# Mixer of a macaron transformer block: where TensorE takes the token sums of the hgrn output at the end of a round

## The chip, the cores and the metric

One of the cores of a Trainium2 chip runs the whole kernel. The metric is the device time of one execution in microseconds (us); less is better. Three executions of the kernel before were timed, and one more was profiled.

## The reference

The model is one block: a feed-forward layer at half weight, a mixer, and a second feed-forward layer at half weight, each behind an RMS norm modulated by a vector computed from `c`. There are 1024 tokens of width 1024. The mixer projects the tokens and has two branches. Eight attention heads of width 64 use a forgetting attention (softmax of q·k plus a difference of summed log gates). Four hgrn heads of width 128 use a gated linear recurrence in chunks. What matters here is the end of an hgrn head:

```python
o_h = _hgrn2(heads_k(qh), heads_k(fh), heads_k(ih), lb)
o_h = _rms(o_h, hgrn_out_g.reshape(N_HGRN_HEADS, HGRN_VDIM)).reshape(B, S, D_HGRN)
o_h = o_h * jax.nn.silu(gh)
return jnp.concatenate([o_a, o_h], axis=-1) @ w_out
```

`_rms(x, g)` is `x * rsqrt(mean(x*x) + EPS) * g`, with the mean over the 128 values that one head has for one token. All of it is in float32.

## The kernel before, in words

Tokens lie along the free axis, features on the 128 partitions. A large product runs in three passes of reduced-precision float (`three_pass`, L559 to L561): high by high, high by low and low by high parts. An item of `triples` is one such set of three matmuls with 512 columns; a unit of 16 items makes a [128 features, 1024 tokens] projection in PSUM.

The mixer has four rounds. Round i does the attention of a pair of heads (`attention(i)`) and then hgrn head i (`hgrn(i)`). The program is written out per engine, with semaphores between the engines. Rounds are joined by a hardware loop: `attention(0)`, then three times [`hgrn(i)`, `attention(i + 1)`], then `hgrn(3)` as the last round. The order of the instructions of each engine is that of the code, and the projections of a later step are put by hand between the small steps of the attention and of the hgrn head, to fill TensorE.

End of `hgrn(i)`, not the last round:

- TensorE multiplies out the head's output into PSUM pair 2 (L852, L854) and transposes v for the next attention (`v_turn`, L764).
- ScalarE makes one part of the keys (`k_st`, L1154), squares the output into `dec[:, 1]` (L1233, semaphore `g_osq`), copies v from PSUM (L1162), copies the output with its gain into `mixed` (L1236, semaphore `g_oc`, after which pair 2 is free), and takes the root of the token sums (`rms_root`, L1008).
- VectorE makes the low parts of the keys (L1593, L1594, semaphore `a_lo`), then that of v (L1599), and multiplies `mixed` by the gate (L1732).
- TensorE waits for `g_osq` and for `a_n` (keys normed) and makes the token sums: `token_sums(hgrn_rms, dec[:, 1])`, 8 products of a [128, 128] block of squares with a column of ones, 16 matmul instructions on L574, into PSUM pair 3.

Start of `attention(i + 1)`, with `pending` true: step n of 18 has on TensorE the scores of tile n (`scores`, L706 to L709, into PSUM pair 2; tile 0 waits for `a_lo`, for the loaded gate rows and for `g_oc`), then some items of `triples` (three at n = 0), at n = 0 `turn_back` (L581: eight transposes that bring the inverse norms, spread over 128 rows of `dec[:, 1]`, to PSUM pair 3), and then the transposes of the probabilities of tile n - 1 (L720). ScalarE has at n = 0 the exp of tile 0 (L1081, which needs another function table than the root), then the spread of the inverse norms (`rms_spread`, L1014), then the high part of a weight unit (L1068). VectorE has at n = 0 the row maximum (L1503), the inverse of the row sums and the scaling (L1509, L1511), the inverse of the roots (`rms_inverse`, L1358), and the low part of the weight unit (L1495); at n = 1 `mix_hgrn_out` (L1577) multiplies `mixed` by the norms. The scores of tile n wait for the exp of tile n - 1.

SyncE loads raw weight units from HBM when VectorE has finished with the raw buffer.

Of the kernel before, what the change touches and what calls it, by code (L numbers as in the profile page):

```python
# [35 lines left out]
def build(nc, x, c, w_ada, b_ada, g_norm1, ffn1_w_in, ffn1_w_out, g_norm_mix, w_in_mix, b_fgate,  # L36
# [51 lines left out]
    with ctx:  # L88
# [78 lines left out]
        dec = ov("dec", [P, 2, S], F32, 56)  # L167
# [122 lines left out]
        a_n = sem("qk_normed")  # L290
# [40 lines left out]
        g_osq = sem("hgrn_out_squared")  # L331
# [14 lines left out]
        hgrn_rms = InverseRms("hgrn_out_rms", P, 1, 3)  # L346
# [209 lines left out]
        def _(pe):  # L556
# [14 lines left out]
            def token_sums(r, squares):  # L571

                for t in range(TT):
                    last = pe.matmul(pair(r.p_)[:, t * r.blocks:(t + 1) * r.blocks], squares[:, t * P:(t + 1) * P],  # L574
                                     block_ones[:, 0:P:HD] if r.blocks == 2 else ones[:, 0:1], start=True, stop=True)
                last.then_inc(r.summed, 1)

            def turn_back(r, spread, turn):
                pe.wait_ge(r.spread, turn)
                for t in range(TT):  # L580
                    last = pe.transpose(pair(r.p_)[:, t * P:(t + 1) * P], spread[:, t * P:(t + 1) * P], ident[:, :])  # L581
                last.then_inc(r.turned, 1)
# [95 lines left out]
            def triples(n, slot, p_, t0, t1, free):  # L678

                if t0 == 0:  # L680
                    pe.wait_ge(s_unitLo, U_MIX + n + 1)
                for t in range(t0, t1):
                    hf, k = t // KD, t % KD
                    if k == 0:
                        free(hf)
                    cs = slice(hf * BANK, (hf + 1) * BANK)
                    last = three_pass(ps[:, p_, hf], w_hi[slot][:, k], w_lo[slot][:, k],
                                      h_hi[:, k, cs], h_lo[:, k, cs], k == 0, k == KD - 1)
                    if k == KD - 1:
                        last.then_inc(m_half, 1)  # L690
# [47 lines left out]
            def attention(i, pending):  # L738


                n0 = 4 + PER_I * i
                free = [lambda hf: pe.wait_ge(a_g, 2 * i + 2),
                        lambda hf: pe.wait_ge(m_copied, 2 + 10 * i + 1 + hf),
                        lambda hf: pe.wait_ge(m_copied, 2 + 10 * i + 3 + hf),
                        lambda hf: pe.wait_ge(m_copied, 2 + 10 * i + 5 + hf)]
                fill = [0, 3] + [5 + 3 * n for n in range(6)] + [23 + 3*n for n in range(8)] + [46, 49, 48 + I_BESIDE]
                for n in range(2 * TT + 2):
                    if n < 2 * TT:
                        scores(i, n)

                    for t in range(fill[n], fill[n + 1]):
                        unit = t // 16
                        triples(n0 + unit, unit % 2, 0, t % 16, t % 16 + 1, free[unit])
                    if n == 0 and pending:
                        turn_back(hgrn_rms, dec[:, 1], i)
                    if n >= 3 and n % 2 == 1:
                        pv(i, (n - 3) // 2)
                    if 1 <= n <= 2 * TT:
                        turn_probs(i, n - 1)
# [20 lines left out]
            def hgrn(i, last_round):  # L780

                n0 = 4 + PER_I * i
                unit_i = lambda t0, t1: triples(n0 + 3, 1, 0, t0, t1, lambda hf: pe.wait_ge(m_copied, 2 + 10 * i + 5 + hf))

                def unit_q(t0, t1):
                    if not last_round:
                        triples(n0 + 4, 0, 1, t0, t1, lambda hf: pe.wait_ge(t_lo, 2 * TT * (i + 1)))

                def unit_k(t0, t1):
                    if not last_round:  # L790
                        triples(n0 + 5, 1, 0, t0, t1, lambda hf: pe.wait_ge(m_copied, 2 + 10 * i + 7 + hf))

                def unit_v(t0, t1):
                    if not last_round:
                        triples(n0 + 6, 0, 1, t0, t1, lambda hf: pe.wait_ge(a_g, 2 * i + 3))
                unit_i(I_BESIDE, 8)
                pe.wait_ge(g_kdT, i + 1)
                pe.wait_ge(t_O, TT * (i + 1))
                turn(kd_cols, g_kdP)
                unit_i(8, 16)  # L800
                level(i, 0)
                unit_q(0, 8)
                pe.wait_ge(m_copied, 2 + 10 * i + 8)
                pe.wait_ge(g_kd, i + 1)
                turn(stage, g_iT)
                level(i, 1)
                unit_q(8, 16)
                pe.wait_ge(g_v, i + 1)
                for t in range(TT):
                    last = pe.matmul(pair(3)[:, t * P:(t + 1) * P], kk[:, t * P:(t + 1) * P], qh[:, t * P:(t + 1) * P],  # L810
                                     start=True, stop=True)
                last.then_inc(g_diag, 1)
                level(i, 2)
                unit_k(0, 8)
                if last_round:
                    w_out_part(0, 0, 3)
                pe.wait_ge(g_diagC, i + 1)
                for t in range(TT - 1):
                    last = pe.matmul(pair(3)[:, t * P:(t + 1) * P], kd[:, t], v_tok[:, t], start=True, stop=True)
                last.then_inc(g_dS, 1)  # L820
                level(i, 3)
                unit_k(8, 16)
                if last_round:
                    w_out_part(1, 0, 2)
                else:
                    pe.wait_ge(g_state, 7 * (i + 1))
                    qk_sum_next(i, 0)
                level(i, 4)
                if last_round:
                    w_out_part(1, 2, 3)  # L830
                unit_v(0, 8)
                if not last_round:
                    turn_back(qk_rms, stage, 2 * i + 3)
                    qk_sum_next(i, 1)
                level(i, 5)
                if last_round:
                    pe.wait_ge(g_state, 7 * NG)
                    pe.wait_ge(n_add, PAIRS)
                    token_sums(attn_rms, osq_sum)
                unit_v(8, 14)  # L840
                level(i, 6)
                if not last_round:
                    turn_back(k_rms, k_stage, 2 * i + 4)
                else:
                    turn_back(attn_rms, orstd, 1)
                unit_v(14, 16)
                pe.wait_ge(g_state, 7 * (i + 1))
                pe.wait_ge(g_qb, i + 1)
                pe.wait_ge(l_cp, 7 * (i + 1))
                for t in range(TT):  # L850
                    dst = pair(2)[:, t * P:(t + 1) * P]
                    last = pe.matmul(dst, v_tok[:, t], A[:, t], start=True, stop=t == 0)  # L852
                    if t:
                        last = pe.matmul(dst, state[:, t], qb[:, t * P:(t + 1) * P], start=False, stop=True)  # L854
                last.then_inc(g_o, 1)
                if not last_round:
                    v_turn(i + 1)
                else:
                    w_out_part(0, 3, KD - 1)
                    pe.wait_ge(n_t, PAIRS)  # L860
                pe.wait_ge(g_osq, i + 1)
                if not last_round:
                    pe.wait_ge(a_n, 2 * i + 4)
                token_sums(hgrn_rms, dec[:, 1])
                if last_round:
                    w_out_part(1, 3, KD - 1)
                    turn_back(hgrn_rms, dec[:, 1], NG)
                    pe.wait_ge(g_oc, NG)
                    w_out_part(2, 0, KD - 1)

            def w_out_part(d, n0, n1):

                if n0 == 0:
                    pe.wait_ge(s_unitLo, U_MIX + N_MIX_IN + d + 1)
                for n in range(n0, n1):
                    k = W_OUT_ORDER[n]
                    if d <= 1:
                        pe.wait_ge(m_lo, n + 1)
                    for hf in range(HALVES):
                        cs = slice(hf * BANK, (hf + 1) * BANK)  # L880
                        last = three_pass(ps[:, d % 4, hf], w_hi[d % 4][:, k], w_lo[d % 4][:, k],
                                          h_hi[:, k, cs], h_lo[:, k, cs], n == 0, n == KD - 1)
                    if n == KD - 1:
                        last.then_inc(p_done, 1)
# [982 lines left out]
```

## Time and profile before

| | us |
|---|---|
| median of three runs | 2304.47 |
| lowest and highest | 2303.02, 2307.39 |
| the profiled execution, its time | 2303.41 |
| its span, first to last instruction | 2301.7 |
| TensorE busy (matmuls) | 2188.3 |
| VectorE busy | 1078.2 |
| ScalarE busy | 649.8 |
| mean granted TensorE clock | 0.978 of full speed |

Times in the rows are counted from the start of the span. PE is TensorE's matmuls, PEld its weight loads, ACT ScalarE, DVE VectorE, POOL GpSimd. A matmul's duration includes its way through the array, so successive ones overlap. The granted clock has two levels, 1.2 and 2.4 GHz; 1.00 is the upper one all the time. In a timeline row the bracket at its end is how long the engine sat idle before it, and what ended that. The three places that the change touches are near 1020, 1178 and 1335 us.

### The profile page before, as it was taken

How to read it: one execution, taken by the hardware profiler on the slowest of the kernel's cores; microseconds unless marked ns; L12 is line 12 of the kernel's file. 1: busy time of each engine (PE TensorE's matmuls, PEld its weight loads, DVE VectorE, ACT ScalarE, POOL GpSimd, SP SyncE). 2: the span in 40 equal slices, each digit the busy share in tenths (PEclk: the TensorE clock that was granted, in tenths of full speed). 3: DMA queues.
4: the chain of work that ended last, by engine and by line, in shares of the span. 5: the costliest groups of instructions: out<-in, count | busy, mean ns of one | idle time of the engine just before them, and what ended most of it. 6: DMA issues, size and time to landing. Idle time of an engine off the chain costs nothing.

```text
span 2301.7 us, 25853 instructions
## 1 busy us (share of the span) xinstructions
PE 2188.3 (95%) x10561; PEld 1828.7 (79%) x10561; DVE 1078.2 (47%) x1181; ACT 649.8 (28%) x799; POOL 99.0 (4%) x163
## 2 busy tenths in 40 slices
PE   5999999999999898998998998998999999999998
PEld 4788888888888677787877877887888888888887
DVE  6644444433232755666566567635323333333324
ACT  5211111111110345455455456313211111111102
POOL 6000000000000000000000000000000000000000
PEclk7999999999999899999999999898999999999999
DMA  8334432311111201110100111212111111101102
GB/s 329 130 100 128 128 101 92 108 55 29 54 55 46 92 14 29 29 28 19 30 19 21 28 28 34 95 37 64 55 55 55 53 39 55 45 28 55 55 28 73
DMA packets 157571, 145.02 MB, mean 63 GB/s; under 512 B 4532, under 2 KB 140844, under 8 KB 156844
## 3 DMA queue, kind: packets, MB, share of 16 engines
q1 hardware_dynamic: 131956, 78.18, 11.5%
q0 software_dynamic: 17024, 61.09, 7.6%
q10 hardware_dynamic: 8504, 4.47, 0.7%
q8 instruction: 70, 1.15, 0.2%
q14 instruction: 17, 0.14, 0.0%
HBM read 135.07 MB, written 8.65 MB: 62 GB/s over the span
## 4 chain that ended last, share of the span: by engine, by line
PE 83%; DVE 7%; ACT 5%; issue 3%; DMA 1%; ACTq 0%; DVEq 0%; SPq 0%
PE ps L559 25%; PE ps L561 25%; PE ps L560 25%; PE ps L772 1%; PE ps L720 1%; PE ps L574 1%; DVE neg_max L1503 1%; PE ps L567 1%; DMA ada_ring<-in_w_ada_dram 1%; ACT probs L1081 1%; DVE ada_acc L1390 1%; PE ps L706 1%; DMA ada_first<-in_w_ada_dram 0%; PE ps L709 0%; ACT L1081 0%
## 5 line engine op out<-in xcount | busy, mean ns | idle before, releaser
L559 PE MATMUL ps<-h_hi,w_hi 128*128 128x512 f32 x2000 | 792.7, 396 | 18.9 <-DVE h_lo L1370 12.3
L561 PE MATMUL ps<-h_hi,w_lo 128*128 128x512 f32 x2000 | 785.4, 393 | 0.0
L560 PE MATMUL ps<-h_lo,w_hi 128*128 128x512 f32 x2000 | 784.8, 392 | 0.0
L559 PEld LDWEIGHTS ps<-h_hi,w_hi 128*128 128x128 f32 x2000 | 379.6, 190 | 96.6 <-issue 17.2
L561 PEld LDWEIGHTS ps<-h_hi,w_lo 128*128 128x128 f32 x2000 | 379.1, 190 | 81.2
L560 PEld LDWEIGHTS ps<-h_lo,w_hi 128*128 128x128 f32 x2000 | 379.8, 190 | 76.1
L1446 DVE SCALAR_TENSOR_TENSOR xT<-ps,gate,xT 128x1024 f32<-128x1024 f32 x176 | 223.6, 1282 | 181.5 <-PE ps L561 181.5
L559 PE MATMUL ps<-act_hi,w_hi 128*128 128x512 f32 x704 | 274.3, 390 | 0.0
L561 PE MATMUL ps<-act_hi,w_lo 128*128 128x512 f32 x704 | 273.9, 389 | 0.0
L560 PE MATMUL ps<-act_lo,w_hi 128*128 128x512 f32 x704 | 273.9, 389 | 0.0
L1437 DVE TENSOR_TENSOR gated<-ps,gated 128x1024 f32<-128x1024 f32 x44 | 53.9, 1225 | 450.2 <-ACT gated L993 450.2
L993 ACT ACTIVATE gated<-ps 128x1024 f32<-128x1024 f32 x44 | 45.3, 1029 | 557.3 <-PE ps L561 557.3
L986 ACT ACTIVATE w_hi<-raw 128x1024 fp32r<-128x1024 f32 x40 | 42.4, 1061 | 518.1 <-DMA raw<-in_ffn_w_out_dram 303.6
L561 PEld LDWEIGHTS ps<-act_hi,w_lo 128*128 128x128 f32 x704 | 132.1, 188 | 27.5
L560 PEld LDWEIGHTS ps<-act_lo,w_hi 128*128 128x128 f32 x704 | 132.2, 188 | 27.3
L559 PEld LDWEIGHTS ps<-act_hi,w_hi 128*128 128x128 f32 x704 | 132.2, 188 | 27.3
L1431 DVE TENSOR_TENSOR w_lo<-raw,w_hi 128x1024 fp32r<-128x1024 f32 x40 | 48.9, 1222 | 129.3 <-ACT w_hi L986 129.3
L1422 DVE TENSOR_TENSOR w_lo<-raw,w_hi 128x1024 fp32r<-128x1024 f32 x88 | 103.6, 1218 | 0.4 <-ACT w_hi L969 0.3
L969 ACT ACTIVATE w_hi<-raw 128x1024 fp32r<-128x1024 f32 x88 | 87.8, 1044 | 8.0 <-DMA raw<-in_ffn_w_in_dram 8.0
L1390 DVE SCALAR_TENSOR_TENSOR ada_acc<-ada_ring,c_silu,ada_acc 128x1024 f32<-128x1024 f32 x42 | 53.9, 1284 | 67.6 <-DMA ada_ring<-in_w_ada_dram 66.7
L1081 ACT ACTIVATE probs<-ps,neg_max 128x128 f32<-128x128 f32 (+3 forms) x64 | 47.5, 742 | 112.4 <-DVE neg_max L1503 112.0
L1439 DVE TENSOR_TENSOR act_lo<-gated,act_hi 128x1024 fp32r<-128x1024 f32 x44 | 53.9, 1226 | 49.6 <-ACT act_hi L997 49.6
(229 smaller groups left out, 1959.7 us busy)
## 6 DMA issues: line engine op xcount, KB each, us to landing
raw<-in_ffn_w_in_dram SPq DMA_DIRECT2D x88, 512.0 KB, 4.5
ada_ring<-in_w_ada_dram POOLq DMA_DIRECT2D x48, 512.0 KB, 5.4
raw<-in_ffn_w_out_dram POOLq DMA_DIRECT2D x42, 512.0 KB, 4.5
raw<-in_w_in_mix_dram SPq DMA_DIRECT2D x29, 512.0 KB, 3.9
ada_first<-in_w_ada_dram POOLq DMA_DIRECT2D x8, 1024.0 KB, 9.5
x_rows<-in_x_dram SPq DMA_DIRECT2D x4, 1024.0 KB, 10.6
ada_second<-in_w_ada_dram POOLq DMA_DIRECT2D x4, 1024.0 KB, 15.1
x_spill<-xT SPq DMA_DIRECT2D x1, 4096.0 KB, 11.1
```

The source lines that it names most:

```text
L559: pe.matmul(dst, whi, mhi, start=start, stop=False)
L560: pe.matmul(dst, whi, mlo, start=False, stop=False)
L561: return pe.matmul(dst, wlo, mhi, start=False, stop=stop)
L969: act.activation(w_hi[2 * s + i], raw[:, i], ACT.Copy).then_inc(s_unitHi, 1)
L993: act.activation(gated[:, :], pair(2 * s), ACT.Silu).then_inc(f.silu, 1)
L1081: act.activation(probs[:, n % 2, 0:L], pair(2)[:, 0:L], ACT.Exp, bias=neg_max[:, n % 2:n % 2 + 1], accum_out=row_sum[:, n % 2:n % 2 + 1]). ...
L1390: dve.scalar_tensor_tensor(acc, src, c_silu[:, k:k + 1], acc, ALU.mult, ALU.add).then_inc(s_adaA, 1)
L1422: dve.tensor_tensor(w_lo[2 * s + i], raw[:, i], w_hi[2 * s + i].bitcast(F32), ALU.subtract).then_inc(s_unitLo, 1)
L1431: dve.tensor_tensor(w2_lo[:, s], raw2[:, :], w2_hi[:, s].bitcast(F32), ALU.subtract).then_inc(f.w2_lo, 1)
L1437: dve.tensor_tensor(gated[:, :], pair(2 * s + 1), gated[:, :], ALU.mult).then_inc(f.act, 1)
L1439: dve.tensor_tensor(act_lo[parity][:, s], gated[:, :], act_hi[parity][:, s].bitcast(F32), ALU.subtract).then_inc(f.act_lo, 1)
L1446: dve.scalar_tensor_tensor(xT[:, d], pair(down_pair(f, g, d)), gate[:, f.gate, d:d + 1], xT[:, d], ALU.mult, ALU.add).then_inc(f.x, 1)
```

## The change

In the rounds that are not the last, the two waits and the token sums of the hgrn output's squares leave the end of `hgrn(i)` and stand behind the scores of tile 0 of `attention(i + 1)` and ahead of its first `triples`. In the last round they stay where they were. ScalarE's and VectorE's programs are unchanged.

```diff
@@ attention(i, pending), TensorE @@
                 for n in range(2 * TT + 2):
                     if n < 2 * TT:
                         scores(i, n)
-
+                    if n == 0 and pending:
+                        pe.wait_ge(g_osq, i)
+                        pe.wait_ge(a_n, 2 * i + 2)
+                        token_sums(hgrn_rms, dec[:, 1])
                     for t in range(fill[n], fill[n + 1]):
                         unit = t // 16
                         triples(n0 + unit, unit % 2, 0, t % 16, t % 16 + 1, free[unit])
@@ hgrn(i, last_round), TensorE @@
                 else:
                     w_out_part(0, 3, KD - 1)
                     pe.wait_ge(n_t, PAIRS)
-                pe.wait_ge(g_osq, i + 1)
-                if not last_round:
-                    pe.wait_ge(a_n, 2 * i + 4)
-                token_sums(hgrn_rms, dec[:, 1])
                 if last_round:
+                    pe.wait_ge(g_osq, i + 1)
+                    token_sums(hgrn_rms, dec[:, 1])
                     w_out_part(1, 3, KD - 1)
                     turn_back(hgrn_rms, dec[:, 1], NG)
                     pe.wait_ge(g_oc, NG)
```

## Rows read from the trace of the kernel before

**Rows 1.** The page: engines' busy time, and the chain by engine.
```profile
PE 2188.3 (95%) x10561; PEld 1828.7 (79%) x10561; DVE 1078.2 (47%) x1181; ACT 649.8 (28%) x799; POOL 99.0 (4%) x163
...
PE 83%; DVE 7%; ACT 5%; issue 3%; DMA 1%; ACTq 0%; DVEq 0%; SPq 0%
```

**Rows 2.** Timeline, round 0, TensorE: start, duration, engine, line, out<-in [idle before <-releaser].
```profile
1015.93 1.04 PE L764 MATMUL ps<-ident,v_cols 128*128 128x128 f32 x8
...
1018.29 1.95 PE L574 MATMUL ps<-ones,dec 128*128 128x1 f32 x16 [1.32 <-ACT dec L1233]
...
1020.43 0.30 PE L706 MATMUL ps<-k_st,q_st 128*128 128x128 f32 x1 [0.20 <-ACT mixed L1236]
...
1020.75 0.45 PE L559 MATMUL ps<-h_hi,w_hi 128*128 128x512 f32 x1
...
1022.63 0.39 PE L561 MATMUL ps<-h_hi,w_lo 128*128 128x512 f32 x1
...
1024.15 1.09 PE L581 MATMUL ps<-ident,dec 128*128 128x128 f32 x8 [1.13 <-ACT dec L1014]
...
1025.00 0.36 PE L706 MATMUL ps<-k_st,q_st 128*128 128x256 f32 x1
```

**Rows 3.** Timeline, round 0, ScalarE.
```profile
1019.17 1.11 ACT L1236 ACTIVATE mixed<-ps,cols 128x1024 f32 x1
...
1020.27 0.27 ACT L1008 ACTIVATE rms<-ps,eps_col 128x8 f32<-128x8 f32 x1
...
1020.56 1.28 ACT L1081 ACT_TABLE_LOAD   x1
...
1021.92 0.37 ACT L1081 ACTIVATE probs<-ps,neg_max 128x128 f32<-128x128 f32 x1
...
1023.04 1.05 ACT L1014 ACTIVATE dec<-rms 128x1024 f32<-128x1024 f32 x1 [0.66 <-DVE rms L1358]
```

**Rows 4.** Timeline, round 0, VectorE.
```profile
1018.36 0.68 DVE L1594 CAST k_st<-k_st 64x1024 fp32r<-64x1024 f32 x1
...
1021.60 0.28 DVE L1503 TENSOR_REDUCE neg_max<-ps 128x1 f32<-128x128 f32 x1
...
1022.81 0.20 DVE L1358 RECIPROCAL rms<-rms 128x8 f32<-128x8 f32 x1
```

**Rows 5.** Timeline of TensorE elsewhere: sixteen sums, and first scores, after idle times.
```profile
792.59 2.66 PE L574 MATMUL ps<-ones,sq_sum 128*128 128x1 f32 x16 [3.84 <-DVE sq_sum L1354]
...
832.66 1.84 PE L574 MATMUL ps<-block_ones,stage 128*128 128x2 f32 x16
...
851.72 3.58 PE L574 MATMUL ps<-block_ones,stage 128*128 128x2 f32 x16 [5.25 <-ACT stage L1141]
...
868.25 0.30 PE L706 MATMUL ps<-k_st,q_st 128*128 128x128 f32 x1 [3.12 <-issue]
...
1556.04 3.57 PE L574 MATMUL ps<-ones,sq_sum 128*128 128x1 f32 x16 [3.72 <-DVE sq_sum L1354]
```

**Rows 6.** Waits of TensorE from 943 to 1520 us: total, times, longest.
```profile
PE ps L706 <- ACT probs L1081: 19.7, 24, 1.6
```

**Rows 7.** Timeline, ScalarE, a weight unit converted in the second attention.
```profile
1047.81 1.07 ACT L1068 ACTIVATE w_hi<-raw 128x1024 fp32r<-128x1024 f32 x1
```

**Rows 8.** Stretches: length, busy time of PE, PEld, DVE, ACT, POOL; granted clock; DMA.
```profile
1177.70:1182.90 5.20, 4.81 (x20) 3.71 (x21) 2.52 (x7) 3.88 (x6) 0.00 (x0) 0.67 0.00 0
1334.50:1339.10 4.60, 3.42 (x20) 2.74 (x21) 2.02 (x6) 3.84 (x6) 0.00 (x0) 1.00 0.00 0
...
868.20:872.30 4.10, 4.05 (x13) 3.24 (x13) 1.97 (x4) 1.40 (x3) 0.00 (x0) 0.58 0.01 2
```

**Rows 9.** Timeline, round 1, TensorE.
```profile
1177.73 0.30 PE L706 MATMUL ps<-k_st,q_st 128*128 128x128 f32 x1 [0.20 <-ACT mixed L1236]
...
1181.46 1.70 PE L581 MATMUL ps<-ident,dec 128*128 128x128 f32 x8 [0.36 <-ACT dec L1014]
1182.92 0.36 PE L706 MATMUL ps<-k_st,q_st 128*128 128x256 f32 x1
```

## The prediction

> **What bounds the kernel now.** I read the page first. TensorE works 95% of the span and holds 83% of the chain that ended last [rows 1], so the time falls or rises only where TensorE starts earlier or later. I then read the timeline at the end of the first round, engine by engine, as the edit touches just these microseconds, three times in the kernel.
>
> TensorE [rows 2]: the v transposes end at 1015.93 + 1.04 = 1016.97, TensorE idles, the sixteen small matmuls of the token sums run from 1018.29 to 1020.24, and the first scores start at 1020.43. After them come nine large matmuls from 1020.75, an idle of 1.13 us, the transposes of `turn_back` at 1024.15 and the second scores at 1025.00.
>
> What ended each wait? The scores write the PSUM pair that ScalarE reads in L1236. This ends at 1019.17 + 1.11 = 1020.28 [rows 3], and the scores' row gives this as their releaser. The keys' last piece on VectorE had ended at 1018.36 + 0.68 = 1019.04 [rows 4]. So the sums, over at 1020.24, lie wholly inside a wait that TensorE has anyway. This is the first thing to see: both releasers end within 0.04 us, so taking the sums away leaves the scores waiting for the other.
>
> The second thing is ScalarE's order [rows 3]: L1236, root of the token sums (L1008, 1020.27), loading of the exp table (1020.56, 1.28 us), exp of the first scores (1021.92), then, after VectorE's reciprocal at 1022.81 [rows 4], the spread (1023.04), which releases `turn_back`. Row max ends at 1021.60 + 0.28 = 1021.88, table load at 1021.84: exp has no slack against either. The root stands ahead of exp in program order and the edit doesn't touch ScalarE.
>
> **The change, part by part.** No instruction is added or removed and no DMA is issued by the moved step. The two waits (squares written, keys normed) move along. Both were satisfied before 1018.29, where the sums ran [rows 2], so behind the scores they cost nothing; their cover is the wait for L1236, and if that went they would still be over by 1018.3.
>
> *Removed ahead of the scores:* 1.95 us of sums. The scores still wait for L1236, so the gain is bounded by 1020.43 - 1020.28 = 0.15 us a round, and below by 0. I take 0: the gap of a semaphore would remain. Nothing upstream moves, since ScalarE's square and gain copy come from the output product ahead.
>
> *Added behind the scores:* the sums start where the first large matmul did, at 1020.75. At full clock sixteen such matmuls behind other work take 1.84 us, as at 832.66 [rows 5]. They end at 1022.59. In the kernel before the root starts 0.03 us after the sums' end (1020.24 to 1020.27), so it starts at 1022.62: 2.35 us later than 1020.27. Behind it the table load, exp, reciprocal, spread and `turn_back` keep their distances, 1024.15 - 1020.27 = 3.88 us, because each is released by the one before or stands next in its queue. The nine large matmuls take 1022.63 + 0.39 - 1020.75 = 2.27 us [rows 2]; they would end at about 1024.9 and `turn_back` start at 1026.50. TensorE's idle of 1.13 us grows to about 1.6. So the round loses 2.35 us, more than the sums' own duration.
>
> *Who waits for it:* the second scores stand behind `turn_back`. All later waits of TensorE in the attention are on the exp of its own previous scores (19.7 us in 24 waits over the rounds [rows 6]), so they shift with it and absorb nothing. Vector work queued behind the reciprocal (`mix_hgrn_out`, the low parts of weights) shifts as well. The weight conversion of the third unit is at 1047.81 with no wait printed [rows 7], and its load is issued by SyncE when VectorE frees the raw buffer. That shifts along with its user. I take absorption as 0; its bounds are 0 and the full 2.35 us.
>
> *The clock.* Here is the choice that sizes the forecast. In the kernel before the idle of 1.32 us, the sums and the scores alternate [rows 2]. After the edit TensorE does nothing from 1016.97 to 1020.43, 3.46 us at a stretch, then only scores and sums until the large matmuls. What follows such an idle in this trace [rows 5]? After 3.84 us the same sums took 2.66 us, after 5.25 us 3.58, after 3.72 us 3.57. After 3.12 us the first scores of the first attention ran at full speed, and the clock was at 0.58 over that stretch [rows 8], that is at 1.2 GHz for most of it. Even the shorter idle of round 1 had the low clock behind the scores: 0.67 granted [rows 8], and `turn_back` took 1.70 us instead of 1.09 [rows 9]. From first to second scores that round took 1182.92 - 1177.73 = 5.19 us, against 4.57 in round 0 [rows 2, 9], so that 0.62 us is paid already once. After an idle of 3 to 5 us there is no case at full clock. I therefore price the sums at the low clock: wholly (3.58) they end at 1024.33 and the round loses 4.09 us; partly (2.66) 1023.41 and 3.17 us. Bounds per round are 2.35 (full clock throughout) and 4.09 + 0.61 = 4.70 (low also over `turn_back`).
>
> The Trainium skill, page "TensorE: Matmul & The Clock Gate", section on HAM oscillation, says that a long gap between matmul bursts puts TensorE back to its half clock; the idles of [rows 5] agree. Its Part 1 warns that which matmuls come out slow changes from run to run and should not be fitted; no single profile can show that. By the rule alone each round would be of the slow kind, and by the warning the mix of whole and partial is open.
>
> *The sum.* Two rounds wholly and one partly at the low clock, less what round 1 pays already: 2 x 4.09 + 3.17 - 0.62 = 10.7 us. The last round's sums stay where they were, and cost nothing new. The profiled execution took 2303.41 us (span 2301.7), so it becomes 2314.1. That execution was 1.06 us under the median 2304.47; on the median I get 2315.2, and say 2315.
>
> **The rivals.** A, *full clock*: the same chain, but the sums run at 2.4 GHz, as in rounds 0 and 2 before (granted clock 1.00 in round 2 [rows 8]). 3 x 2.35 = 7.05, less 0.62 if round 1's low clock goes too: 6.4 to 7.1 us, about 2311. For it: the low clock met one of three short idles only. Against it: all idles over 3 us in [rows 5] had it.
>
> B, *not slower*: the sums fill the idle ahead of `turn_back`. Place: ScalarE's queue at the first exp. It decides if exp starts by about 1021.92 in spite of the late root, with the root squeezed in behind it. Then TensorE pays only 1.84 - 1.13 = 0.71 us a round, 2.1 us in all, about 2306.6, and an earlier start of the scores (up to 0.15 us) takes some back. For it: the idle is there and the exp doesn't need the root's data. Against it: in all three rounds the rows stand in program order, and a table load lies between the two.
>
> C, *the scores come much earlier*: if L1236 were not their last wait they could start at 1019.04 instead of 1020.43, 1.39 us sooner, and with the full-clock sums the root would be 2.35 - 1.39 = 0.96 us late: 2.9 us in all, about 2307. The code makes them wait for this read of their PSUM pair, so this is nearly excluded.
>
> The Trainium skill, same page, section on the architectural detail, says that ScalarE's queue is strictly first in, first out. By that B is impossible; without it, B stays a small chance, since the trace shows only that nothing overtook.
>
> **How the numbers follow.** Forecast with low clock 0.69, A 0.17, B 0.08, C 0.02, and 0.04 for something dearer or for low clocks elsewhere that vanish. Differences of under 0.2%, 4.6 us, cannot be told from none; the line is 2309.1. The forecast and A lie above it, A's lower end close (3 x 2.35 - 0.62 - 3 x 0.15 = 6.0, or 2309.4 on the profiled time), B and C within it. Faster needs both a gain at the scores and a vanished low clock: 0.03. Same: B, C and the bottom of A, 0.11. Slower: 0.86. The range goes from A's bottom, a little under for partial absorption, 2308.5, to 3 x 4.70 = 14.1 on the median, 2318.6, plus the spread of runs: 2319.
>
> **What would show it.** Scores still start some 3.4 us after the v transposes, released by L1236. The sums take 2.6 to 3.6 us behind them, the root's row shows a wait for L574 of 2.3 to 4.1 us, which is absent now, and exp starts 0.08 us after its table load instead of behind the row max. The wait of `turn_back` for the spread grows from 1.13 us where the large matmuls run at full clock, and is near nothing where they are slow. The granted clock falls below 1 in all three rounds. The forecast is wrong in size if the sums take 1.84 us there (A), and in kind if exp precedes the root (B) or the scores start before 1020 (C), or if the second half of the attention wins the delay back.

## The result and the profile after

| | before | changed |
|---|---|---|
| first comparison, median (us) | 2304.78 | 2312.64 |
| second comparison (run `after_again`), median | 2303.27 | 2314.58 |
| profiled execution, its time | 2303.41 | 2312.07 |
| its span | 2301.7 | 2310.3 |
| TensorE busy | 2188.3 | 2195.0 |
| mean granted TensorE clock | 0.978 | 0.974 |

The changed kernel is slower by 7.9 us in the first comparison, ratio 1.004 (95% interval 1.0026 to 1.0054), and by 11.3 us in the second, 1.0045 (1.0032 to 1.0059). The forecast was 2315 us with a range of 2308.5 to 2319. One of the eight executions of the changed kernel in the first comparison took 2517.27 us at a mean granted clock of 0.829: the ratio leaves it out, and the median without it is 2312.28. Lines of the changed kernel have numbers up to three higher: L767 was L764, L1009 was L1008, L1082 was L1081, L1237 was L1236.

Timeline of TensorE in the changed kernel, round 0, the counterpart of [rows 2]:

```profile
1018.58 0.30 PE L706 MATMUL ps<-k_st,q_st 128*128 128x128 f32 x1 [3.46 <-ACT mixed L1237]
1018.72 0.23 PE L708 MATMUL ps<-causal_bf,ident_bf 128*128 128x128 bf16 x1
1018.76 0.30 PE L709 MATMUL ps<-k_aug,q_aug 68*128 68x128 f32 x1
1018.91 2.04 PE L574 MATMUL ps<-ones,dec 128*128 128x1 f32 x16
1020.81 0.77 PE L559 MATMUL ps<-h_hi,w_hi 128*128 128x512 f32 x1
...
1024.17 0.39 PE L561 MATMUL ps<-h_hi,w_lo 128*128 128x512 f32 x1
1024.80 1.09 PE L581 MATMUL ps<-ident,dec 128*128 128x128 f32 x8 [0.24 <-ACT dec L1015]
1025.65 0.36 PE L706 MATMUL ps<-k_st,q_st 128*128 128x256 f32 x1
```

The first scores still wait for L1237, now through an idle of 3.46 us. From them to `turn_back` it is 1024.80 - 1018.58 = 6.22 us, against 3.72 before [rows 2]. ScalarE at the same place, the counterpart of [rows 3]:

```profile
1017.32 1.11 ACT L1237 ACTIVATE mixed<-ps,cols 128x1024 f32 x1
1020.99 0.27 ACT L1009 ACTIVATE rms<-ps,eps_col 128x8 f32<-128x8 f32 x1 [2.55 <-PE ps L574]
1021.27 1.28 ACT L1082 ACT_TABLE_LOAD   x1
1022.57 0.37 ACT L1082 ACTIVATE probs<-ps,neg_max 128x128 f32<-128x128 f32 x1
```

The root, which had no wait before, waits 2.55 us for the sums, and table load and exp stand behind it. The row maximum is ready at 1019.75 + 0.28 = 1020.03, in VectorE's timeline of the same stretch:

```profile
1019.75 0.28 DVE L1504 TENSOR_REDUCE neg_max<-ps 128x1 f32<-128x128 f32 x1
1023.06 0.16 DVE L1510 RECIPROCAL row_inv<-row_sum 128x1 f32<-128x1 f32 x1 [3.02 <-ACT probs L1082]
```

So exp starts 2.54 us after its input. Rounds 1 and 2, TensorE (the counterpart of [rows 9]):

```profile
1178.88 0.44 PE L706 MATMUL ps<-k_st,q_st 128*128 128x128 f32 x1 [3.46 <-ACT mixed L1237]
...
1179.47 3.51 PE L574 MATMUL ps<-ones,dec 128*128 128x1 f32 x16
1182.85 0.77 PE L559 MATMUL ps<-h_hi,w_hi 128*128 128x512 f32 x1
...
1188.11 0.36 PE L706 MATMUL ps<-k_st,q_st 128*128 128x256 f32 x1
...
1341.04 0.30 PE L706 MATMUL ps<-k_st,q_st 128*128 128x128 f32 x1 [3.47 <-ACT mixed L1237]
...
1341.36 3.51 PE L574 MATMUL ps<-ones,dec 128*128 128x1 f32 x16
...
1349.57 0.36 PE L706 MATMUL ps<-k_st,q_st 128*128 128x256 f32 x1
```

The granted clock over the three stretches from first to second scores, and over round 1's idle (columns as in [rows 8]):

```profile
1018.60:1025.60 7.00, 6.76 (x35) 5.66 (x36) 1.99 (x5) 3.92 (x6) 0.00 (x0) 0.76 0.00 0
1175.40:1178.90 3.50, 0.04 (x2) 0.05 (x1) 3.45 (x4) 3.29 (x4) 0.00 (x0) 0.80 0.56 148
1178.90:1188.10 9.20, 9.20 (x36) 8.01 (x37) 2.34 (x7) 4.01 (x6) 0.00 (x0) 0.52 0.00 0
1341.00:1349.60 8.60, 8.49 (x37) 7.40 (x37) 2.05 (x6) 4.00 (x6) 0.00 (x0) 0.60 0.00 0
```

From first to second scores the three rounds take 7.07, 9.23 and 8.53 us, together 24.83, against 4.57 + 5.19 + 4.57 = 14.33 before: 10.5 us more at the three places. The span grew by 8.6. The other 1.9 us came back elsewhere: the first place is reached 1.85 us sooner (1018.58 for 1020.43), where no instruction differs, and from the third place to the end it takes 1.85 us less, with 1.8 us more between the places. No run shows where such shifts come from. Over the 82 executions of the kernel before in the later comparisons the time goes with the mean granted clock (correlation -0.91; 2298.14 us at 0.979, 2313.43 us at 0.970), so low clocks elsewhere in the kernel are the likely source.

What held `turn_back` at the changed places? The root's chain did, but TensorE's own queue was nearly as long. In round 1 the nine large matmuls ran at the low clock up to the very start of `turn_back`, and the spread ended 0.06 us before it, at 1185.72 + 1.05 = 1186.77:

```profile
1186.40 0.63 PE L561 MATMUL ps<-h_hi,w_lo 128*128 128x512 f32 x1
1186.83 1.52 PE L581 MATMUL ps<-ident,dec 128*128 128x128 f32 x8
```

```profile
1185.72 1.05 ACT L1015 ACTIVATE dec<-rms 128x1024 f32<-128x1024 f32 x1 [0.66 <-DVE rms L1359]
```

In round 2 it is much the same (last large matmul over at 1348.65, spread at 1348.67, `turn_back` at 1348.72), and in round 0 TensorE was idle for 0.24 us. An estimate from these rows: at the clock that these rounds had, an early root alone would have won no more than 0.4 us in any of them.

### The profile page after: what moved, and what is told of

Same layout as the page of the kernel before. It is cut to its first block, busy times and chain, and to the rows that moved or that the text cites. A ratio compares the mean times of both kernels' runs of the same rounds, so it can differ in the third digit from the quotient of the medians.

```text
span 2310.3 us, 25853 instructions
## 1 busy us (share of the span) xinstructions
PE 2195.0 (95%) x10561; PEld 1834.5 (79%) x10561; DVE 1077.7 (47%) x1181; ACT 649.3 (28%) x799; POOL 99.1 (4%) x163
## 3 DMA queue, kind: packets, MB, share of 16 engines
q1 hardware_dynamic: 131956, 78.18, 11.5%
## 4 chain that ended last, share of the span: by engine, by line
PE 84%; DVE 6%; ACT 5%; issue 2%; DMA 1%; ACTq 0%; SPq 0%; DVEq 0%
PE ps L559 26%; PE ps L561 25%; PE ps L560 25%; PE ps L775 2%; PE ps L574 1%; PE ps L720 1%; DVE neg_max L1504 1%; PE ps L567 1%; DMA ada_ring<-in_w_ada_dram 1%; ACT probs L1082 1%; PE ps L706 1%; DVE ada_acc L1391 1%; ACT L1082 1%; PE ps L581 0%; PE ps L709 0%
## 5 line engine op out<-in xcount | busy, mean ns | idle before, releaser
L1082 ACT ACTIVATE probs<-ps,neg_max 128x128 f32<-128x128 f32 (+3 forms) x64 | 47.4, 741 | 112.2 <-DVE neg_max L1504 112.0
```

Of the source, the lines that this page charges most:

```text
L1082: act.activation(probs[:, n % 2, 0:L], pair(2)[:, 0:L], ACT.Exp, bias=neg_max[:, n % 2:n % 2 + 1], accum_out=row_sum[:, n % 2:n % 2 + 1]). ...
```

## The experiments

**Time on TensorE, or the root?** The first try, e1, put light work behind the scores and left the real sums ahead:

```diff
 # kernel before, attention(i, pending), TensorE
                         scores(i, n)
+                    if n == 0 and pending:
+                        for t in range(TT):   # unused result
+                            pe.matmul(ps[:, 3, 1, 16 + t:17 + t], ident[:, :], ones[:, 0:1],
+                                      start=True, stop=True)
```

> The kernel before, with sixteen more small matmuls of the same shape as the sums (identity by a column of ones, result unused) behind the first scores of attentions 1 to 3; the real sums stay ahead of the scores, so the root isn't late. My theory (the change costs by holding the root, which holds the exp): TensorE's idle of 1.13 us ahead of turn_back absorbs most of the 1.84 us, 0.71 us a round remains, about +2 us in all (2306.5 to 2307), and exp still starts about 1.5 us after the first scores. Rival (the sums' own time on TensorE is what costs): 1.84 us a round, +5.5 us (2310).

Measured: 2316.1 us, 1.0053 (1.0039 to 1.0067). Both expectations fail: 11.5 us over the kernel before, where 2 and 5.5 were expected. In its profile the granted clock was 0.69, 0.69 and 0.77 over the 3.5 us ahead of the first scores, and 0.52 to 0.54 behind them; the added sums took 3.51 us each time. First to second scores took 8.81, 8.82 and 9.09 us, with the exp still soon: in round 1 scores at 1179.86, and then, on ScalarE,

```profile
1180.04 0.27 ACT L1018 ACTIVATE rms<-ps,eps_col 128x8 f32<-128x8 f32 x1 [1.01 <-PE ps L574]
1180.33 1.28 ACT L1091 ACT_TABLE_LOAD   x1
1181.62 0.37 ACT L1091 ACTIVATE probs<-ps,neg_max 128x128 f32<-128x128 f32 x1
```

In this profile the low clock was there before the added work: the real sums, which the edit leaves alone, took 2.98, 2.97 and 2.71 us instead of 1.95. Slow matmuls then bounded the place, with no wait ahead of `turn_back`, here in round 1:

```profile
1187.40 0.63 PE L561 MATMUL ps<-h_hi,w_lo 128*128 128x512 f32 x1
1187.82 1.10 PE L589 MATMUL ps<-ident,dec 128*128 128x128 f32 x8
```

So this run can't separate the two theories at full clock. At the low clock it says something: with the root early its places took 8.8 to 9.1 us, as long as rounds 1 and 2 of the changed kernel (9.23 and 8.53) with the root late. The separation needs heavy work, and identical work in both arms. In the next pair, e8 and e9, eight large matmuls stand behind the scores; in e9 their last one gives the root's signal in place of the last sum:

```diff
 # kernel before, attention(i, pending), TensorE
                         scores(i, n)
+                    if n == 0 and pending:
+                        for m in range(8):
+                            last = pe.matmul(ps[:, 3, 1], h_hi[:, 0, 0:P], h_hi[:, 0, 0:BANK],
+                                             start=True, stop=True)
+                        last.then_inc(hgrn_rms.summed, 1)      # e9 only; the sums' own signal
+                                                               # is then left out in rounds 0 to 2
```

> The kernel before, with eight large matmuls (512 columns, result unused, 1.82 us at full clock) behind the first scores of attentions 1 to 3; the sums and their signal to the root stay ahead of the scores. TensorE gets the same extra time behind the scores as in the changed kernel, but heavy work and no late root. My theory: exp starts 1.5 us after the first scores, turn_back is bounded by the large matmuls, first to second scores 5.3 us, 0.7 us a round, +2 us (2306.5 to 2307). Rival (time on TensorE behind the scores is what costs): 1.8 us a round, +5.5 us.

> The same instructions as e8, only that in rounds 0 to 2 the root's signal comes from the last of the eight large matmuls instead of the last sum. My theory: the root starts about 2.35 us later than in the kernel before, exp about 3.9 us after the first scores, turn_back has an idle of 1.6 us ahead of it, first to second scores 6.9 us at full clock, 1.6 us a round over e8, that is 4.5 to 5 us over e8 and +7 us over the kernel before (2311). Rival (the root's place doesn't matter, TensorE's work does): the same time as e8 within 1 us.

Measured in one comparison: e8 2305.87 us, 1.0006 (0.9992 to 1.0021), no difference that can be told from before; e9 2314.69 us, 1.004 (1.0025 to 1.0054). The same instructions, only the place of one signal: 8.8 us. The clock doesn't explain it: over the twelve executions of each the mean granted clock was 0.976 and 0.975. Thereby it is shown that a root which is late by eight large matmuls costs this much by itself. It isn't shown that the changed kernel would lose its delay with an early root, since there the sums add light work as well (e1 above and e6 below). Where e8 ran at full clock its round came out as expected, `turn_back` released by nothing but TensorE's own queue and 1024.85 - 1019.81 = 5.04 us between the scores:

```profile
1019.81 0.30 PE L714 MATMUL ps<-k_st,q_st 128*128 128x128 f32 x1 [0.20 <-ACT mixed L1247]
...
1020.13 2.04 PE L760 MATMUL ps<-h_hi 128*128 128x512 f32 x8
...
1024.06 1.04 PE L589 MATMUL ps<-ident,dec 128*128 128x128 f32 x8
1024.85 0.36 PE L714 MATMUL ps<-k_st,q_st 128*128 128x256 f32 x1
```

In its other two places the granted clock was 0.67 and 0.61, and they took 7.33 and 7.92 us. The three places together are then 6.0 us longer than before, and the span of the same execution only 2.2 us (2303.9 for 2301.7), so the length of the places is not the time of the kernel.

The size of e9 over e8 was expected at half. Its profile is of its slowest execution, 2321.39 us: its three places all fell into the low clock (0.73, 0.73, 0.72 granted) and took 9.02 us each, with the eight large matmuls at 3.72 instead of 2.04 us and the root behind them. Even so `turn_back` stood waiting for the spread for 1.35 to 1.49 us in each round, as here in round 1:

```profile
1193.88 1.09 PE L590 MATMUL ps<-ident,dec 128*128 128x128 f32 x8 [1.43 <-ACT dec L1027]
```

**The clock.** Two edits, e2 and e7, fill the idle ahead of the first scores in the changed kernel, one with heavy and one with light work:

```diff
 # changed kernel, end of hgrn(i), TensorE, not the last round
                     v_turn(i + 1)
+                    pe.wait_ge(a_n, 2 * i + 4)
+                    extra_large(12)                      # e2: 12 matmuls of 512 columns, unused
+                    pe.wait_ge(g_osq, i + 1)             # e7 instead: sixteen small ones
+                    extra_sums(dec[:, 1])
```

> The changed kernel, with twelve large matmuls (512 columns, result unused, about 2.7 us) in TensorE's idle ahead of the first scores of attentions 1 to 3. My theory (full clock price 2.35 us a round, the rest of the loss is the low clock brought by the idle): the granted clock stays 1.00 over the three sites, the sums take 1.84 us, the distance from first to second scores is 6.9 us in each, and the time is 2310 to 2312, a little under the changed kernel. Rival (the low clock doesn't depend on this idle): sums of 3.5 us and distances of 8.5 us or more stay in two of the three rounds, time as the changed kernel or above.

> The changed kernel, with sixteen small matmuls over the same squares (result unused) also at the old place, so that TensorE's idle is 1.3 us as before but nothing large runs in it. If idleness alone lowers the clock: three sites at 1.00 and 6.9 us from first to second scores, time as e2. If the clock asks for heavier work than the sums are: low clock in at least two of the three sites, 7.0 to 9.2 us, time as the changed kernel, about 2312.5. I hold the second the likelier, 0.6.

Measured: e2 2310.52 us, 1.0026 (1.0014 to 1.0038); e7 2317.78 us, 1.0059 (1.0042 to 1.0077). e2's three places took 7.07, 6.91 and 6.91 us. All three were expected at full clock, and two of them were so throughout:

```profile
1020.50:1027.60 7.10, 6.81 (x36) 5.75 (x37) 2.01 (x6) 3.95 (x6) 0.00 (x0) 0.76 0.00 0
1178.30:1185.20 6.90, 5.22 (x36) 4.50 (x37) 1.99 (x5) 3.95 (x6) 0.00 (x0) 1.00 0.00 0
1339.60:1346.50 6.90, 5.21 (x35) 4.50 (x36) 2.03 (x6) 3.92 (x6) 0.00 (x0) 1.00 0.00 0
```

6.91 us is what the step by step sum for full clock gave (6.9), and there the wait ahead of `turn_back` stands open, in round 2 on TensorE:

```profile
1339.95 1.89 PE L574 MATMUL ps<-ones,dec 128*128 128x1 f32 x16
...
1343.64 0.40 PE L561 MATMUL ps<-h_hi,w_lo 128*128 128x512 f32 x1
1345.69 1.09 PE L589 MATMUL ps<-ident,dec 128*128 128x128 f32 x8 [1.66 <-ACT dec L1025]
```

The forecast was an idle of 1.6 us. e7 has an idle of 1.41 us, nearly that of the kernel before, but its places had 0.60, 0.54 and 0.53 granted and took 8.11, 8.87 and 9.13 us. So the long idle isn't needed: a stretch that held only short idles and small matmuls was followed by the low clock too, in all three places of this profile. Over all executions the mean granted clock was 0.971 in e7 and 0.976 in e2, against 0.975 in the kernel before and 0.972 in the changed kernel (run `after_again`). The Trainium skill, page "TensorE: Matmul & The Clock Gate", section on HAM oscillation, speaks of idle gaps. The changed kernel agrees, with 0.76, 0.52 and 0.60 granted over the places behind its idles of 3.46 us, and in e7 small matmuls in the gap didn't help.

**Root and exp.** In e6 ScalarE's step on the sums goes behind the exp, on top of e2. A square root there would need its table back, so a scaled copy takes its place, and the square root of the hgrn norm is left out in these rounds:

```diff
 # e2, ScalarE, end of hgrn(i)
-                rms_root(hgrn_rms, i + 1)
                 if last_round:
+                    rms_root(hgrn_rms, i + 1)
 # e2, ScalarE, attention, n == 0, behind exp_tile(i, 0)
+                        act.wait_ge(hgrn_rms.summed, i)
+                        act.activation(rms[:, 0:TT], pair(3)[:, 0:TT], ACT.Identity,
+                                       bias=eps_col[:, 0:1], scale=1.0 / P).then_inc(hgrn_rms.root, 1)
                         rms_spread(hgrn_rms, dec[:, 1], i)
```

> As e2, and in rounds 0 to 2 ScalarE's step on the token sums stands behind the first exp and is a scaled copy with bias in place of the square root, so that neither it nor a second table load is ahead of the exp; the square root of the hgrn norm is left out in these rounds. My theory (the cost is the root in exp's way): exp starts about 1.5 us after the first scores as in the kernel before, turn_back is bounded by the large matmuls, 0.7 us a round is lost against before, first to second scores 5.3 us, time about 2305.5 to 2307, that is 4 to 5 us under e2. Rival (the sums' time on TensorE costs): no more than 1 us under e2.

Measured: 2311.9 us, 1.003 (1.0015 to 1.0045), no gain on e2, where 4 to 5 us were expected. The exp and the spread came early, and the time did not follow. Round 2 on ScalarE, with the first scores at 1339.52:

```profile
1341.00 0.37 ACT L1092 ACTIVATE probs<-ps,neg_max 128x128 f32<-128x128 f32 x1 [0.32 <-DVE neg_max L1517]
...
1341.77 0.27 ACT L1117 ACTIVATE rms<-ps,eps_col 128x8 f32<-128x8 f32 x1 [0.31 <-PE ps L574]
1342.31 1.06 ACT L1025 ACTIVATE dec<-rms 128x1024 f32<-128x1024 f32 x1 [0.27 <-DVE rms L1372]
```

Exp came 1.48 us after the scores, and the spread 2.79, where e2 had it at 1344.59 - 1339.63 = 4.96. But TensorE's nine large matmuls then ran at the low clock, and they, not the spread, bounded `turn_back`, at 1345.34:

```profile
1341.60 0.74 PE L559 MATMUL ps<-h_hi,w_hi 128*128 128x512 f32 x1
1342.14 0.63 PE L560 MATMUL ps<-h_lo,w_hi 128*128 128x512 f32 x1
...
1345.34 1.03 PE L589 MATMUL ps<-ident,dec 128*128 128x128 f32 x8
```

Its places took 8.05, 6.59 and 6.61 us at 0.60, 0.74 and 0.74 granted, those of e2 7.07, 6.91 and 6.91. The early root won 0.3 us in two of them, and no run shows it beside the moved sums at full clock. Why the low clock met all three rounds of e6 and one of e2 was not settled.

**What the first scores wait for.** On both kernels ScalarE's copy with gain goes ahead of its copy of v:

```diff
 # ScalarE, end of hgrn(i); VectorE's two dependents are swapped likewise
                 act.activation(dec[:, 1], pair(2), ACT.Square).then_inc(g_osq, 1)
-                if not last_round:
-                    v_part(i + 1)
                 act.activation(mixed[:, PAIRS + i], pair(2), ACT.Identity, ...).then_inc(g_oc, 1)
+                if not last_round:
+                    v_part(i + 1)
```

> The changed kernel, with ScalarE's copy with gain (which releases the first scores) ahead of its copy of v, and VectorE's two steps that hang on them swapped likewise. My theory (the first scores wait for this copy, and the moved sums therefore win nothing at the front): the wait ahead of the scores shrinks from 3.46 to about 2.4 us in all three rounds, and the time is 3 us under the changed kernel, or a little more where the shorter idle spares a low clock. Rival (something else, such as the keys, binds the scores at the same time): the wait stays above 3.2 us and the time as the changed kernel.

> The kernel before with the same two swaps as e4 (copy with gain ahead of the copy of v). My theory: with the sums ahead of the scores, the sums' end (2.14 us behind which the scores start) binds once the copy is early, so the scores win no more than 0.15 us a round and the time is that of the kernel before within 1.5 us, unlike e4 over the changed kernel. Rival (the copy alone binds the scores in both orders): 3 us faster than before.

e4: 2310.34 us, beside 2314.58 of the changed kernel in the same comparison, 4.2 us less, where 3 were expected. The wait shrank by 0.91 us in all three rounds, here in round 1:

```profile
1180.01 0.45 PE L706 MATMUL ps<-k_st,q_st 128*128 128x128 f32 x1 [2.55 <-ACT mixed L1235]
```

The profile is of e4's slowest execution, 2313.94 us, and its three places had 0.50 granted and took 9.57 or 9.58 us, more than in the changed kernel. The gain is therefore read from the medians, and the shorter wait from the row.

e5: 2305.76 us beside 2304.95, ratio 1.000 (0.9987 to 1.0013). There the scores follow the sums with no wait, in the one round at full clock 1335.69 behind 1333.88, which is 1.81 us instead of 2.14. That is 0.33 us won, where at most 0.15 was expected:

```profile
1333.88 1.95 PE L574 MATMUL ps<-ones,dec 128*128 128x1 f32 x16 [1.32 <-ACT dec L1233]
1335.69 0.31 PE L706 MATMUL ps<-k_st,q_st 128*128 128x128 f32 x1
```

So in the kernel before the sums and L1236 end together, and the one hides the other: with the copy 0.9 us sooner the scores gain a third of that, and taking the sums away left a wait of the same end. What e5 won at the front it lost behind: its swap on VectorE puts the low part of v ahead of the row maximum, and this place took 5.11 us instead of 4.57.

**The changed kernel again.**

> The changed kernel once more, beside the others of this call. Both theories: 6 to 12 us over the kernel before; the profile shows sums between 1.9 and 3.6 us behind the first scores and a granted clock under 1 at the three places, with another mix of wholly and partly low clock than in the first profile.

2314.58 us, 1.0045 (1.0032 to 1.0059). In its profile the sums took 2.06, 2.61 and 3.51 us, and the places 7.08, 8.26 and 9.43, together 24.77: another mix, nearly the first profile's sum. `turn_back` again started 0.06 us behind the spread's end in rounds 1 and 2, with TensorE busy up to it.

**A better version.** If light stretches and idle are what costs here, heavy work belongs between them. e3 adds five unused large matmuls ahead of the sums of the kernel before; e10 puts useful ones there:

```diff
 # kernel before, TensorE
 # attention(i, pending)
+                if pending:
+                    fill = [2] + [min(f + 3, 48 + I_BESIDE) for f in fill[1:]]
 # end of hgrn(i), not the last round
                     v_turn(i + 1)
+                    pe.wait_ge(a_n, 2 * i + 4)
+                    triples(n0 + PER_I, 0, 0, 0, 2, lambda hf: pe.wait_ge(a_g, 2 * i + 4))
```

> The kernel before with five large matmuls (1.14 us, result unused) in TensorE's idle of 1.32 us ahead of the sums. My theory: the low clock at these places gets rarer (granted 1.00 in all three sites of most profiles), the three sites take 4.57 us each, and the time is 0 to 2 us under the kernel before. Rival (the sums alone bring the low clock, whatever is beside them): no change of the clock or the time.

> The kernel before with useful work in place of a fill: in rounds 0 to 2, two items of the next projection (six large matmuls, 1.37 us) run in the idle ahead of the sums, and in attentions 1 to 3 all later items stand three places earlier, so that the idle ahead of turn_back gets one item as well. My theory (light stretches and idle are what costs here): up to 2.06 us a round, that is 2 to 6 us under the kernel before, less what the last steps of the attention lose of their cover. Rival (the steps' own chain from scores to exp bounds the attention): within 1.5 us of the kernel before.

Measured beside 2304.95 us: e3 2303.33, 0.9993 (0.9981 to 1.0006), not told from no change; one of its three places still had a granted clock of 0.67. e10 2302.08, 0.9988 (0.9977 to 0.9998), 2.9 us under the kernel before. This is the lowest median, but its interval only just leaves out no change, and it can't be told from e3. The mean granted clock was 0.976 in e3 and 0.977 in e10, 0.974 in the kernel before beside them. The items stand in what was idle and the scores are no later:

```profile
1017.88 0.48 PE L559 MATMUL ps<-h_hi,w_hi 128*128 128x512 f32 x1
...
1019.12 0.39 PE L561 MATMUL ps<-h_hi,w_lo 128*128 128x512 f32 x1
...
1019.45 1.95 PE L574 MATMUL ps<-ones,dec 128*128 128x1 f32 x16
1021.59 0.30 PE L706 MATMUL ps<-k_st,q_st 128*128 128x128 f32 x1 [0.19 <-ACT mixed L1240]
...
1025.31 1.09 PE L581 MATMUL ps<-ident,dec 128*128 128x128 f32 x8 [0.44 <-ACT dec L1018]
```

In this profile all three places took 4.56 or 4.57 us at a granted clock of 1.00, which is what the places at full clock took in the kernel before. The up to 2.06 us a round that were expected don't show there.

## Why the prediction was right, point by point

- *The scores win nothing at the front.* Right. They are released by L1237 after 3.46 or 3.47 us in all three rounds; e4 moved this releaser and the scores moved with it, e5 showed the sums at the same end.
- *The root is late, and exp with it.* Right: the rows show it in all three rounds, and e8 against e9 shows that a late root costs time. The prediction left out that at the low clock TensorE's own queue, sums and large matmuls, is as long as the chain: it foresaw that the wait of `turn_back` would vanish there, and didn't draw from it that two causes end together. e1 and e6 show the second. The root's waits of 2.55, 4.28 and 4.01 us were forecast as 2.3 to 4.1. The chain behind the root took 1024.80 - 1020.99 = 3.81 us, not 3.88: before, exp had waited for the row maximum and started 0.08 us after its table, now 0.02. The prediction expected 0.08 still.
- *Full clock price 2.35 us a round.* Right. e2's two rounds at full clock cost 6.91 - 4.57 = 2.34.
- *Low clock price 4.09 us wholly, 3.17 partly, two and one of them, less 0.62: 10.7 us.* In the profile 3.96 in round 2, 9.23 - 5.19 = 4.04 in round 1 and 2.50 in round 0, 10.5 in all. Round 0 was priced too dear, since the low clock came only late in its sums (2.04 us instead of 2.66). That the mix was two and one is in part luck: the second profile had sums of 2.06, 2.61 and 3.51 us. Its three places came to nearly the same total.
- *Absorption 0.* Right within the place: nothing on the chain from `turn_back` on was shorter. The sum had no term for the rest of the kernel, which took 1.9 us less in the first profile and 24.77 - 14.33 - (2309.1 - 2301.7) = 3.0 us less in the second. The medians don't ask for such a term: in microseconds the two intervals are about 6.0 to 12.4 and 7.4 to 13.6, and 7.9, 11.3 and the forecast's 10.7 lie in both.
- *Rival A, full clock (6.4 to 7.1 us).* Not what happened: all three places had the low clock. e2, which had full clock in two of three places, was 6.0 us over the kernel before.
- *Rival B, exp ahead of the root.* Fell: program order holds in every round. The Trainium skill's strict order for ScalarE's queue (page "TensorE: Matmul & The Clock Gate", section on the architectural detail) agrees with the rows: root at 1020.99, table load at 1021.27, exp at 1022.57.
- *Rival C, scores much earlier.* Fell, in the changed kernel and even in e4, where 0.91 us was won.

The least certain step was the choice between 2.35 and 4.09 us; it was taken from four rows with idles of over 3 us, and they gave the right size. The reason was narrower than the prediction had it: behind three of the four idles stood light work as well (behind the fourth, large matmuls), and e7 had the low clock with an idle of 1.41 us. My expectation for e1 failed by the same point: I priced light work behind the scores at full clock, 2 us, and it cost 11.5.

## What to carry to other kernels

A step that lies in a wait costs nothing where it is; before it is moved, see whether the wait has a second releaser that ends at the same time, for then the move wins nothing. Then look at who consumes the moved step's result, and what stands behind that consumer in its engine's queue: here a 0.27 us root held an exp, and with it TensorE. Then look at what TensorE does meanwhile: where its own queue is as long as the chain, mending the chain alone wins nothing (e6). Last, see whether small matmuls come to stand next to an idle; in e1 and e7, which add more of them, the low clock stood over all three places, and e10, with large matmuls between the idle and the small ones, had none in its profile.

## What the runs showed of the hardware that was not expected

- With sixteen more one-column matmuls (e1, e7) the granted clock over these places was 0.52 to 0.60, although TensorE was less idle than in the changed kernel, which had 0.52 to 0.76.
- Twelve large matmuls right ahead of the scores did not always keep the clock up: in e2's first round it fell near the end of the sums (2.06 us), in e6 within the sums of round 0 (2.32 us) and behind them in rounds 1 and 2 (1.89 us).
- The time moves without any edit: the kernel before ranged from 2298.14 to 2313.43 us over the later comparisons, with mean granted clocks from 0.969 to 0.979. A difference of 1.6 us (e3) could not be told from none with twelve executions beside 29, and one of 2.9 us (e10) only just.
